# Decoder trunk on one core: the indexer key chunk with its high and low weight halves side by side, and the first layer's norm vectors loaded one chunk later

**Profile.** The page is one execution under the profiler, slowest core; times in us unless marked ns, Lnnn a source line. Parts: engine busy times, 40 slices in busy tenths (PEclk is TensorE's granted clock), DMA queues, the critical chain, the costliest instruction groups (busy, mean ns, idle before and its releaser), DMA issues.

```text
span 2457.2 us, 30005 instructions
## 1 busy us (share of the span) xinstructions
PE 2430.9 (99%) x12620; PEld 2067.2 (84%) x12620; DVE 1489.5 (61%) x1968; ACT 1110.9 (45%) x1485; POOL 65.4 (3%) x84
## 2 busy tenths in 40 slices
PE   9999999999999999999999999999999999999998
PEld 7888888878888888888878888888788888888886
DVE  5566666676556556466665766666765565555566
ACT  3444544444445344344444454543453443443443
POOL 2000000020000000000110000000200000000001
PEclk9999999999999999999999999999999999999999
DMA  8545555655665665555545555557555556555553
GB/s 295 173 162 174 170 171 165 239 179 189 202 198 189 195 193 188 190 188 189 188 157 172 174 169 172 166 163 248 176 189 190 188 190 197 190 191 193 189 190 119
DMA packets 229654, 457.94 MB, mean 186 GB/s; under 512 B 7408, under 2 KB 12272, under 8 KB 228368
## 3 DMA queue, kind: packets, MB, share of 16 engines
q1 hardware_dynamic: 227904, 444.89, 55.2%
q0 software_dynamic: 1616, 11.14, 1.2%
HBM read 452.33 MB, written 3.67 MB: 186 GB/s over the span
## 4 chain that ended last, share of the span: by engine, by line
PE 93%; DVE 4%; ACT 1%; DMA 1%; issue 0%; SPq 0%; DVEq 0%; ACTq 0%
PE pw L466 33%; PE pw L470 16%; PE pw L485 14%; PE pw L487 14%; PE pw L486 14%; DVE w_lo L990 1%; PE pa L542 1%; PE pa L618 1%; DVE y L1088 1%; PE pa L539 1%; ACT y L865 0%; DMA raw<-in_w_in_dram 0%; DVE act_a L1057 0%; DMA y<-in_x_dram 0%; ACT w_hi L757 0%
## 5 line engine op out<-in xcount | busy, mean ns | idle before, releaser
L990 DVE TENSOR_TENSOR w_lo<-raw,w_hi 128x1024 fp32r<-128x1024 f32 (+1 forms) x820 | 982.4, 1214 | 685.6 <-ACT w_hi L757 677.8
L757 ACT ACTIVATE w_hi<-raw 128x1024 fp32r<-128x1024 f32 (+1 forms) x820 | 847.6, 1046 | 999.2 <-PE pw L487 521.4
L466 PE MATMUL pw<-act_a,w_hi 128*128 128x512 f32 x3456 | 1090.5, 397 | 1.6 <-DVE w_lo L990 1.6
L470 PEld LDWEIGHTS pw<-act_a,w_lo 128*128 128x128 f32 x3456 | 650.0, 188 | 153.6
L470 PE MATMUL pw<-act_a,w_lo 128*128 128x256 f32 x3456 | 679.8, 278 | 0.0
L466 PEld LDWEIGHTS pw<-act_a,w_hi 128*128 128x128 f32 x3456 | 528.6, 189 | 3.4 <-DVE w_lo L990 1.8
L485 PE MATMUL pw<-w_hi,act_b 128*128 128x512 f32 x1216 | 474.3, 390 | 0.1
L487 PE MATMUL pw<-w_hi,act_b 128*128 128x512 f32 x1216 | 473.2, 389 | 0.0
L486 PE MATMUL pw<-w_lo,act_b 128*128 128x512 f32 x1216 | 473.1, 389 | 0.0
L487 PEld LDWEIGHTS pw<-w_hi,act_b 128*128 128x128 f32 x1216 | 228.2, 188 | 47.8
L486 PEld LDWEIGHTS pw<-w_lo,act_b 128*128 128x128 f32 x1216 | 228.3, 188 | 47.1
(11 more groups left out here) (152 smaller groups left out, 1101.3 us busy)
## 6 DMA issues: line engine op xcount, KB each, us to landing
raw<-in_w_up_dram SPq DMA_DIRECT2D x128, 1024.0 KB, 5.3
raw<-in_w_down_dram SPq DMA_DIRECT2D x128, 1024.0 KB, 5.1
raw<-in_w_in_dram SPq DMA_DIRECT2D x124, 1024.0 KB, 5.1
raw<-in_w_out_dram SPq DMA_DIRECT2D x32, 1024.0 KB, 5.2
raw<-in_w_in_dram SPq DMA_DIRECT2D x8, 512.0 KB, 10.7
work<-in_ln_g_dram POOLq DMA_DIRECT2D x4, 1024.0 KB, 4.8
work<-in_ln_b_dram POOLq DMA_DIRECT2D x4, 1024.0 KB, 7.1
raw<-in_w_in_dram SPq DMA_DIRECT2D x8, 288.0 KB, 3.6
```

The source lines that it names most:

```text
L466: nc.tensor.matmul(pw[:, b, :], hi[:, i, cols], act_a[:, k].rearrange("p a t -> p (a t)"), start=(k == 0), stop=False)
L470: last = nc.tensor.matmul(pw[:, b, SEQ:2 * SEQ], lo[:, i, cols], act_a[:, k, 0, :], start=False, stop=(k == KT - 1))
L757: nc.scalar.activation(unit_hi(c, u), raw[:, PAIR * u:PAIR * (u + 1), 0:WIDTH[c]], ACT.Copy) \
L990: V.tensor_tensor(unit_lo(c, u), raw[:, PAIR * u:PAIR * (u + 1), 0:WIDTH[c]], unit_hi(c, u).bitcast(F32), ALU.subtract).then_inc(lo_ready, 1)
```

**Starting point.**

| | before |
|---|---|
| time, median of 3 runs | 2459.38 us (2459.02 to 2459.68) |
| the profiled execution's own time | 2459.1 us |
| its span | 2457.2 us |
| TensorE matmul busy | 2430.9 us (99%), 12620 instructions |
| TensorE weight load busy | 2067.2 us (84%) |
| VectorE busy | 1489.5 us (61%) |
| ScalarE busy | 1110.9 us (45%) |
| chain that ended last, share of TensorE | 93% |
| mean granted TensorE clock | 0.998 |
| DMA, mean over the span | 186 GB/s |

**Computes.**

```python
D_MODEL, SEQ, DEPTH = 2048, 256, 2
IDX_HEADS, IDX_DIM = 16, 128

def hybrid_mixer(x, w_in, w_out, lam_vecs, lam_init, a_g, b_g, c_g, ikn_g, ikn_b, rel_bias):
    h = x @ w_in
    aq, ak, av, bq, bk, bv, cq, ck, cv, iq, ik, iw = jnp.split(h, SPLIT_POINTS, axis=-1)
    ...
    k_idx = layer_norm(ik, ikn_g, ikn_b)
    w_idx = iw * (IDX_HEADS ** -0.5 * IDX_DIM ** -0.5)
    c_out = dsa_attention(..., iq.reshape(b, s, IDX_HEADS, IDX_DIM), k_idx, w_idx,
                          rel_bias[:, A_HEADS:], top_k)
    c_out = rms_norm(c_out.reshape(b, s, C_HEADS * HEAD_DIM), c_g)
    mixed = jnp.concatenate([a_out, b_out, c_out], axis=-1)
    return mixed @ w_out

def reference(x, ...):
    for l in range(DEPTH):
        m = hybrid_mixer(x, w_in[l], ...)
        x = layer_norm(ALPHA * x + m, ln1_g[l], ln1_b[l])
        hdn = jnp.square(jax.nn.relu(x @ w_up[l]))
        x = layer_norm(ALPHA * x + hdn @ w_down[l], ln2_g[l], ln2_b[l])
    return x
```

**Modification.** The low half of the key chunk's weights is written beside the high half, in columns 144 to 287 of the same `w_hi` rows. One product of 288 columns then gives high x high in the bank's columns 0 to 143 and high x low in its columns 144 to 287; a second product of 144 columns adds low x high to the first part. VectorE takes the chunk by copying the second part out and adding the first, where it made one copy. The norm and lambda vectors of the first layer are issued behind chunk 2's weights and no longer behind chunk 1's; the second layer's stay where they were. The other chunks are as before.

```diff
@@ unit_lo
+            if c % NC == IKW:
+
+                return w_hi[:, u % RING * PAIR:(u % RING + 1) * PAIR, KW:2 * KW]
             return w_lo[:, u % RING * PAIR:(u % RING + 1) * PAIR, 0:WIDTH[c]]
@@ block.sync
-                    if layer == 0 and c == IKW:
+                    if layer == 0 and c == IDX0:
                         load_gains(0)
@@ block.tensor
+            def ikw_unit(c, u):
+                pe.wait_ge(lo_ready, c * UNITS + u + 1)
+                for t in range(TT):
+                    b = BANKS[c][t]
+                    if u == 0:
+                        wait_bank(c, b)
+                    for i in range(PAIR):
+                        k = PAIR * u + i
+                        both = w_hi[:, u % RING * PAIR + i, 0:2 * KW]
+                        nc.tensor.matmul(pw[:, b, 0:2 * KW], act_a[:, k, 0, t * P:(t + 1) * P], both, start=(k == 0), stop=False)
+                        last = nc.tensor.matmul(pw[:, b, 0:KW], act_a[:, k, 1, t * P:(t + 1) * P], both[:, 0:KW],
+                                                start=False, stop=(k == KT - 1))
+                    if u == UNITS - 1:
+                        last.then_inc(bank_full[b], 1)
+                    elif t == TT - 1:
+                        last.then_inc(unit_free, 1)
@@ mixer, TensorE
+                        elif lc == IKW:
+                            ikw_unit(c, u)
                         else:
                             token_unit(c, u, act_a if lc < OUT0 else act_b)
@@ take_ikw, VectorE
                     full(c, b)
-                    V.tensor_copy(ikw[:, t, :], pw[:, b, 0:KW]).then_inc(bank_free[b], 1)
+                    did(V.tensor_copy(ikw[:, t, :], pw[:, b, KW:2 * KW]))
+                    steps.wait()
+                    V.tensor_tensor(ikw[:, t, :], ikw[:, t, :], pw[:, b, 0:KW], ALU.add).then_inc(bank_free[b], 1)
                     dve.wait_ge(bank_free[b], USES[c][b] + 1)
```

**After the run.** The kernel needs nearly the same time, 0.35% less.

The changed kernel takes 2450.3 us (2450.06 to 2450.6) against 2459.2 us before: a ratio of 0.9965, 95% interval 0.9955 to 0.9976, so it is faster by 8.9 us.

What follows compares the result with a forecast made beforehand. TensorE, busy 99% of the span, was taken to bound the kernel. Products 6.0 plus wait and slow clock 3.1 minus 0.2 given back make 8.9 us saved, giving 2450.5 us; range 2448.8 to 2454.2.

Steps and rivals of the forecast that it cites:

- Fewer products: Key chunk, each layer: three products of 0.334 us become two of 0.24 us, saving 3.0 us per layer, 6.0 in all.
- The late load: First layer, chunk after the key chunk: 1.62 us of wait and 1.5 us of slow clock should go, 3.1 us.
- The vectors, now behind 4 MB of weights: First layer: vectors land at 53 to 55 us, key transpose wants them normed by about 57.8; little or no wait.
- Given back: VectorE takes the key chunk by copy and add, freeing the next chunk's banks later: 0.2 us lost in all.
- their issue time: First layer: without vectors ahead, the next chunk's first load issues about 2.5 us sooner and lands before 41.

**Why the prediction was right.**

**The measured outcome and its main cause.** The kernel went from 2459.2 to 2450.3 us, where 2450.5 had been forecast. The 8.8 us by which the span fell are found in two places, one in each layer, between the indexer key chunk's first product and the transpose of the keys. In the second layer, 2.70 us: fewer products. In the first, 6.09 us: the same 2.70 us, and 3.40 us that a late weight load and the slow clock behind it had cost. With the later loads alone the kernel took 2455.7 us, and the first layer's stretch lost 3.40 us; putting the new products on top took 2.69 us more in the first layer and 2.70 in the second.

**Fewer products: right in size.** The forecast was that three products of 144 columns, 0.334 us, become two in 0.24 us, worth 3.0 us per layer. The chunk took 10.7 us before and takes 7.75 after (0.242 us a pair), 2.95 us less. The reason behind it held as well: what is saved is a product, not columns (the columns per k-tile and token tile are 432 in both). With products of 72 columns instead of 144 the step stayed at 0.11 us at full clock. The Trainium skill, "TensorE: Matmul & The Clock Gate", section "Back-to-back issue gap", gives the step of a product at full clock as columns divided by 2.4 GHz plus 2.5 ns, by which 144 columns would take an estimated 63 ns and 72 columns 33 ns, and says that at small widths this is too low where each product has a weight load of its own, with about 81 ns measured at 128 columns. The trace agrees that it is too low, and its own step is longer than either figure: 111 ns at both widths in these fp32r products, each with a stationary operand of its own; the measurement decides. In the kernel with the later loads alone, in a window inside that chunk, the weight load was busy for 4.00 of 4.00 us. That the weight load sets the step fits this, but it wasn't tested.

**The late load: right, and worth a little more than forecast.** The forecast was that 1.6 us of wait and 1.5 us of slow clock would go. Before, the first weight piece of the chunk that follows the key chunk was issued at 34.97 us behind six vector loads and landed at 46.2. After, it is issued at 32.44 and lands near 39.6, TensorE passes from one chunk to the next at 43.96 with no wait, and the clock stays at 1.00. The later loads alone gained 3.40 us. The spread of the times goes the same way, which the forecast did not have: 27 executions of the kernel before lay between 2456.6 and 2462.0 us, while the six of the changed kernel spread over 0.54 us and the eleven with the later loads alone over 0.48 us. A landing that varies while TensorE waits for it would do this, but no trace here shows it.

**That both halves are needed** is what made the sum come true, and the forecast had it by placing the saved products and the load on one time axis. Alone, the products gained 2.68 us in the second layer and lost 1.16 in the first: the chunk ended near 44.0, the piece landed at 46.84, and TensorE waited 5.21 us, its clock at 1.2 GHz from the idle stretch until about 53.8 (2457.4 us, not clear of no change). The two halves alone, by those stretches, give 1.5 and 3.4 us; together they give 8.8. The missing 3.9 us are the first layer's products, which pay only when the next chunk's weights are there.

**The clock.** Every fall at a wait shows the same pair of levels, 1.00 and 0.50 of 2.4 GHz: behind waits of 1.62 and 2.92 us, and within one of 5.21 us. The Trainium skill, "TensorE: Matmul & The Clock Gate", Part 1, says that the clock gate is set by how busy TensorE has lately been, and calls the ratio binary; the traces agree on the two levels, with granted clocks of 1.00 and 0.50 and in-between values only in windows that hold a change, and the falls at waits fit the first part. The run with 72-column products has a fall that was not foreseen and that the busy row does not explain: the clock fell under a stream that had no wait in it and in which TensorE's row was busy throughout. What makes a stream of narrow products lose the clock stays open.

**The vectors, now behind 4 MB of weights: no price, but no slack either.** The forecast was that they land at 53 to 55 us and are in time. The last vector of the key norm was issued at 44.91 and took 8.1 us, so it landed near 53.0. Its issue and its time to landing, and the timeline of VectorE after, in which the last line is the norm's first instruction behind the wait for the vectors:

```profile
44.91 0.45 SPq L337 DMA_DIRECT2D gains<-in_idx_k_norm_b_dram  x1
...
gains<-in_idx_k_norm_b_dram SPq DMA_DIRECT2D x1, 64.0 KB, 8.1
...
52.91 0.17 DVE L1093 TENSOR_TENSOR rstd<-step,seed 128x2 f32<-128x2 f32 x1
53.12 0.60 DVE L1159 TENSOR_SCALAR ikw<-ikw,mv,rstd 128x128 f32<-128x128 f32 x2
```

It follows its predecessor with no gap, about 0.1 us behind the landing. The keys are done near 54.9 and transposed at 58.19, so 3 us of slack remain for TensorE.

**Given back: right in kind, too small.** VectorE's added step was put at 0.2 us for both layers. It costs about 0.25 us in each: the chunk's products save 2.95 us, the stretch 2.70. The steps at the start of the next chunk show it: 0.85 us from 45.39 to 46.24 and 0.80 to 47.04, against 0.70 elsewhere. The timeline of VectorE after:

```profile
44.67 0.30 DVE L1144 COPY ikw<-pw 128x144 f32<-128x144 f32 x1
45.00 0.30 DVE L1146 TENSOR_TENSOR ikw<-ikw,pw 128x144 f32<-128x144 f32 x1
45.34 0.29 DVE L1148 BATCH_NORM_STATS2 stats<-ikw 128x6 f32<-128x128 f32 x1
45.55 0.29 DVE L1144 COPY ikw<-pw 128x144 f32<-128x144 f32 x1
45.88 0.30 DVE L1146 TENSOR_TENSOR ikw<-ikw,pw 128x144 f32<-128x144 f32 x1
```

The adds end near 45.3 and 46.2 us, and only then are the two banks free for TensorE's products of 45.39 and 46.24; the 0.15 and 0.10 us by which the two steps exceed the usual one are the price. That the forecast came within 0.2 us is in part luck: this loss, put at 0.2 us, was 0.5 us over both layers, and the wait with the slow clock behind it, put at 3.1 us, was 3.40, so that two errors of 0.3 us cancelled.

**What the early place of the vectors cost.** The forecast named only their issue time (2.5 us) as the way in which they delay the next chunk's first piece; it had the piece land before 41 us, some 5 us earlier than before, and gave no term for the rest. It landed 6.6 us earlier: 2.5 by its issue, and 4.0 because it took 7.2 us in place of 11.24. With the vectors issued early from ScalarE's queue the piece left at 32.34 us and still took 12.21 us, landing at 44.55 against 46.21 before and 39.6 with the vectors later. So most of the delay comes from having the vectors' transfers ahead of or beside the piece, from either queue, and the smaller part from their issue on SyncE's queue. The Trainium skill, "DMA: Bandwidth & Descriptors", section "Issuing engines are not separate DMA queues", says that DMAs started from any engine run on the same 16 DMA engines and interleave; this run agrees: 2454.96 us against 2450.3 with the vectors behind the weights. But the vectors did not delay the piece by filling the DMA engines: in the kernel before, from 37 to 41 us, with the piece issued and not landed, the engines were busy for 0.30 and then 0.22 of the time and moved 100 and 82 GB/s, against 398 GB/s from 44 to 48 us. Why 1 MB of vectors, each spread over 128 partitions, take so long and hold back what is issued behind them stays open.

**What to carry to other kernels.**

Read the saving of a shorter stage against the landing of the next stage's first load, on one time axis: if that load is late already, a shorter stage only waits longer, and the wait may cost a slow clock on top (here the first layer's stretch became 1.16 us longer by it, where the second's became 2.68 us shorter), so move the load first or both at once. Where products are narrow (here 144 columns and less, 0.111 us each), count products and not columns: laying two narrow operands side by side for one product saves most of a step (0.334 us became 0.242), if the bank has room for both results. Small loads that are needed late belong behind the big ones that are needed soon, and here another queue was no substitute for a later place.

**What was not expected of the hardware.**

- The granted clock fell from 1.00 to 0.50 in the middle of a stream of 72-column products that followed each other every 0.11 us with no wait and a TensorE row that was busy throughout. It did so in both layers, and the kernel took 14.6 us more than with 144 columns, where the same number of products in the same steps kept the full clock.
- A weight piece of 1 MB that landed in a median of 5.1 us over the kernel took 12.21 us beside six vector loads on another queue, as it took 11.24 us behind them on its own; in the second case the DMA engines were busy for less than a third of the time from 37 to 41 us.
